# Narrow expert groups of a mixture-of-experts stage: 16 unsplit weight units per group replaced by split ones, with 15 of the subtractions given to GpSimd

## The chip, the cores and the metric

One core of a Trainium2 chip. Times are microseconds (us) on the device. PE is TensorE, DVE VectorE, ACT ScalarE, POOL GpSimd, SP the queue that issues the weight loads. The runs of the kernel before took 1250.78 us (median of three, 1250.56 to 1251.48).

## The reference, cut to what matters

One encoder layer for 256 tokens of width 2048, in float32: an input projection, a long convolution and a spatial gating unit, an output projection, and then a hierarchical mixture of experts. The change concerns the last part alone. There are 4 groups of 4 experts; each token is sent to one group and to two experts inside it.

```python
p_grp = jax.nn.softmax(hf @ w_rg + b_rg, axis=-1)
grp = jnp.argmax(p_grp, axis=-1)
...
top_v, top_i = lax.top_k(le, TOP_K_INNER)
wts = p_sel * jax.nn.softmax(top_v, axis=-1)
...
act = jax.nn.silu(jnp.einsum('bsd,edf->bsef', h, w_gate)) * jnp.einsum('bsd,edf->bsef', h, w_up)
return jnp.einsum('bsef,efd->bsd', act * comb[..., None], w_down)
```

`w_gate` and `w_up` are 16 experts of 2048 x 512, `w_down` 16 of 512 x 2048.

## The kernel before, in words

A float32 product is made of products of rounded parts. A weight block W is copied to a tile of type float32r, which rounds it (`w_hi`, ScalarE, line 420), and the remainder W - w_hi is made by a subtraction (`w_lo`, VectorE, line 791). The activations are split in the same way. TensorE multiplies hi by hi, lo by hi and hi by lo (lines 1843, 1845, 1848).

Weights come in units of 512 KB: two blocks of 128 x 512, so 128 partitions x 1024 numbers. An expert has 24: 8 of w_gate, 8 of w_up, 8 of w_down. A group has 96, in the order gate and up of expert 0 (units 0 to 15), then for e = 1, 2, 3 gate and up of expert e and down of expert e - 1, and at last down of expert 3. So units 16 to 39, 40 to 63 and 64 to 87 are three equal rounds of 16 units of gate and up and 8 of down. SP loads the units in that order into a ring of 16 raw slots (`load_m`, line 275): the load of unit u waits until the slot of unit u - 16 has been read. `w_hi` and `w_lo` are rings of 4 slots (`SPLIT`): ScalarE may write the slot only when PE has done the unit that used it last (`unit_done`).

The four groups run one after the other and are of two kinds (`KINDS = [3, 2, 3, 2]`). The first and third take up to 128 tokens and make three products per block, six matmuls a unit. The second and fourth, the narrow ones, take up to 64 tokens: the hi and lo parts of the activations lie side by side in one tile of 128 columns, so two products per block do, four matmuls a unit, and the two halves of the result are added afterwards by small matmuls with a folded identity (`act_transpose`, line 1887).

In a narrow group two units of each eight of gate and up (`WHOLE = [5, 6]`), 16 of 96, are not split at all. PE multiplies the raw float32 block by an unrounded copy of the activations, `x_whole` (line 1837); this waits for the load alone, and neither ScalarE nor VectorE touch the unit. The copy is made by ScalarE when the tokens are gathered (line 645). Since such units use no split slot, `split_of`, `slot_user` and `split_count` renumber the others.

```python
if u in whole_units(p):
    pe.wait_ge(ld[u % RAW_M], loaded_m(i, u))
    for j, k in ks:
        last = mm(bank[0:HALF, dst], x_whole[:, k - UK * WHOLE[0]], slot_m(u)[:, j], start=False, stop=False)
```

The order of work is written out by hand. Each engine walks through the units of a group and runs extra steps ("hooks") behind given units. VectorE's, beside the subtractions: the additions of the group before into `x_tok` behind units 7 to 14 (line 1300), the product of up with the routing weight (`prod`, line 1358), and for the folded activations two operations of 128 x 256 per expert (lines 1367, 1374). PE has the scatter matmuls of the group before behind units 3 to 10, the folded sums, and near the end of a group the gather of the tokens of the next. GpSimd does five small powers for the norms (`rstd`, line 394) and nothing else.

Of the kernel before, what the change touches and what calls it, by code (L numbers as in the profile page):

```python
# [33 lines left out]
P = 128  # L34
L = 256
# [29 lines left out]

HALF = CAP // 2
KINDS = [3, 2, 3, 2]
WHOLE = [5, 6]
NATIVE = [[GATE_AT[e] + 8 * h + u for e in range(PER) for h in range(2) for u in WHOLE] if kind == 2 else []
          for kind in KINDS]  # L70
AHEAD = [sum(len(n) for n in NATIVE[:p]) for p in range(GROUPS + 1)]
FOLDED = [PER * KINDS[:p].count(2) for p in range(GROUPS)]
GENERAL = GROUPS

# [5 lines left out]
    return isinstance(value, int) and value <= bound  # L80


def whole_units(p):

    return NATIVE[p] if p < GROUPS else []


def split_of(p, u):

    return u - sum(1 for n in whole_units(p) if n < u)  # L90


def slot_user(p, u):

    k = split_of(p, u) - SPLIT
    if k < 0:
        return k
    return next(w for w in range(u) if w not in whole_units(p) and split_of(p, w) == k)


def build(nc, x, w_in, w_hy_out, w_sg_out, w_out, w_gate, w_up, w_down, b_in, filt_w3, hy_skip,
# [4 lines left out]
    with ctx:  # L106
# [3 lines left out]
        def sem(name):  # L110
            return ctx.enter_context(nc.semaphore(name))

        def region(name, words, *layouts):
# [9 lines left out]
        w_hi = sb("w_hi", [P, SPLIT, UK, N], F32R)  # L123
        w_lo = sb("w_lo", [P, SPLIT, UK, N], F32R)
        mid_hi = sb("mid_hi", [P, CT * L], F32R)
        (mid_lo,), (x_whole,) = region(
            "region_m", CT * L,
            [("mid_lo", [P, CT * L], F32R)],
            [("x_whole", [P, UK * max(len(WHOLE), 1), HALF], F32)])
        (feat_hi, feat_lo), (raw_more,) = region(  # L130
            "region_f", 2 * KD * L,
            [("feat_hi", [P, KD * L], F32R), ("feat_lo", [P, KD * L], F32R)],
# [63 lines left out]


        ld = [sem(f"weights_loaded_{i}") for i in range(RAW_M)]
        hi_done, lo_done, unit_done = sem("hi_done"), sem("lo_done"), sem("unit_done")
        x_in = [sem(f"x_in_{c}") for c in range(D // N)]  # L200
        bias_in = [sem("bias_in_0"), sem("bias_in_1")]
        S = {n: sem(n) for n in (
# [22 lines left out]
        def loaded_m(i, u):  # L225

            before_m = M8 if u % RAW_M < RAW else 0
            return 16 * (96 // RAW_M) * i + 16 * (before_m + u // RAW_M + 1)

        def split_count(i8, p, u):  # L230

            return 8 * i8 + split_of(p, u) + 1 - AHEAD[p]

        class Order:

# [31 lines left out]
        def _(sp):  # L267
# [6 lines left out]

            def load_m(i8, p, u, src):

                if u - RAW_M in whole_units(p):
                    sp.wait_ge(unit_done, 8 * i8 + (u - RAW_M + 1))
                else:
                    sp.wait_ge(lo_done, split_count(i8, p, u - RAW_M))  # L280
                if u < RAW:

                    sp.wait_ge(lo_done, 8 * M8 - RAW + u + 1)
                elif u == RAW:

                    sp.wait_ge(unit_done, 8 * M8)
                s = u % RAW_M
                sp.dma_start(slot_m(u), src).then_inc(ld[s], 16)
# [98 lines left out]
        @block.gpsimd  # L387
        def _(pool):
            pool.memset(minus_half[:], -0.5).then_inc(S["half_in"], 1)
            pool.wait_ge(S["half_in"], 1)  # L390
            for n, (k, cols) in enumerate(((0, slice(0, TB)), (1, slice(0, TB)), (2, slice(0, 1)), (2, slice(1, 2)),
                                           (3, slice(0, TB)))):
                pool.wait_ge(S["var_ready"], n + 1)
                pool.tensor_tensor(rstd[:, k, cols], var[:, k, cols], minus_half[:, cols],
                                   ALU.pow).then_inc(S["rstd_ready"], 1)
# [3 lines left out]
        def _(act):  # L399
# [14 lines left out]
            def splits_m(i8, i, p, lo_, hi_, hooks={}):  # L414

                for u in range(lo_, hi_):
                    if u not in whole_units(p):
                        act.wait_ge(ld[u % RAW_M], loaded_m(i, u))
                        act.wait_ge(unit_done, 8 * i8 + (slot_user(p, u) + 1))
                        nc.scalar.activation(w_hi[:, split_of(p, u) % SPLIT], slot_m(u), ACT.Copy).then_inc(hi_done, 1)  # L420
                    for f in hooks.get(u, ()):
                        f()

# [213 lines left out]
            def gather_evac(n, q, src, kind):  # L637

                act.wait_ge(S["ga_mm"], 4 * n + q + 1)
                if kind == 2:  # L640
                    got = bank[:, src].rearrange("p (k s) -> p k s", k=4)
                    for kk in range(4):
                        k = 4 * q + kk
                        if k // UK in WHOLE:
                            nc.scalar.activation(x_whole[:, UK * WHOLE.index(k // UK) + k % UK], got[:, kk, 0:HALF],
                                                 ACT.Copy)
                    nc.scalar.activation(xg_hi[:, 4 * q:4 * q + 4, 0:HALF], got[:, :, 0:HALF],
                                         ACT.Copy).then_inc(S["ga_hi"], 1)
                    return
                nc.scalar.activation(mid_hi[:, q * N:(q + 1) * N], bank[:, src], ACT.Copy).then_inc(S["ga_hi"], 1)  # L650
# [120 lines left out]
        def _(dve):  # L771
# [13 lines left out]
            def splits_m(i8, p, lo_, hi_, hooks={}):  # L785

                for u in range(lo_, hi_):
                    if u not in whole_units(p):
                        dve.wait_ge(hi_done, split_count(i8, p, u))
                        s = split_of(p, u) % SPLIT  # L790
                        V.tensor_tensor(w_lo[:, s], slot_m(u), w_hi[:, s], ALU.subtract).then_inc(lo_done, 1)  # L791
                    for f in hooks.get(u, ()):
                        f()
# [662 lines left out]
        def _(pe):  # L1456
# [366 lines left out]
            def group(i8, i, p, first, last):  # L1823
# [5 lines left out]
                def products(u0, n, hi, lo, dst, start, stop, k0=0):  # L1829

                    for u in range(u0, u0 + n):
                        ks = [(j, k0 + UK * (u - u0) + j) for j in range(UK)]
                        opens, closes = start and u == u0, stop and u == u0 + n - 1
                        if u in whole_units(p):
                            pe.wait_ge(ld[u % RAW_M], loaded_m(i, u))
                            for j, k in ks:
                                last = mm(bank[0:HALF, dst], x_whole[:, k - UK * WHOLE[0]], slot_m(u)[:, j],  # L1837
                                          start=False, stop=False)
                        else:
                            s = split_of(p, u) % SPLIT  # L1840
                            pe.wait_ge(hi_done, split_count(i8, p, u))
                            for j, k in ks:
                                mm(bank[:, dst], hi[:, k], w_hi[:, s, j], start=opens and j == 0, stop=False)  # L1843
                                if kind == 3:
                                    mm(bank[:, dst], lo[:, k], w_hi[:, s, j], start=False, stop=False)  # L1845
                            pe.wait_ge(lo_done, split_count(i8, p, u))
                            for j, k in ks:
                                last = mm(bank[:, dst], hi[:, k], w_lo[:, s, j], start=False,  # L1848
                                          stop=closes and j == UK - 1)
                        last.then_inc(unit_done, 1)  # L1850
                        for f in hooks.get(u, ()):
                            f()
# [204 lines left out]
```

## Time and profile before

| | us |
|---|---|
| median of three runs | 1250.78 |
| the profiled execution | 1250.74 |
| its span | 1248.9 |
| first narrow group, about | 823 to 950 |
| second narrow group, about | 1098 to 1218 |
| busy: PE, DVE, ACT, POOL | 1212.9, 923.0, 704.9, 5.6 |

The span is the time from the first to the last instruction. Busy time is the sum of an engine's instructions; matmuls are pipelined, and their ends are modelled. A row of the timeline has the start, the time from there to the end of the last of so many equal instructions, engine, line, operation and tiles. The granted clock of TensorE is 1.00 of full speed, its upper level, in all of the narrow groups.

### The profile page before, as it was taken

The page shows a single profiled execution, that of the slowest core. Times are in us where ns is not written, and L with a number is a line of the kernel's source. Part 1 is how long each engine was busy: PE and PEld are TensorE (multiplying, and loading weights), DVE is VectorE, ACT ScalarE, POOL GpSimd, SP SyncE. Part 2 cuts the span into 40 slices and gives each one's busy share as a digit, 9 for nine tenths or more (in the row PEclk, how much of TensorE's full clock was granted, in tenths as well). Part 3 has the DMA queues.
Part 4 walks back from the last instruction along what each step waited for, and adds up shares of the span by engine and source line. Part 5 has one row for each costly group of instructions (what it writes and reads, how often), then busy time and mean ns, then how long its engine had stood idle before and what let it go on. Part 6 is the DMA issues. An engine that isn't in the chain of part 4 may idle for free.

```text
span 1248.9 us, 15743 instructions
## 1 busy us (share of the span) xinstructions
PE 1212.9 (97%) x5430; PEld 943.3 (76%) x5430; DVE 923.0 (74%) x1056; ACT 704.9 (56%) x806; POOL 5.6 (0%) x10
## 2 busy tenths in 40 slices
PE   7999999999999999999999999999999999999994
PEld 6788888767877788888888778875668888866563
DVE  4657767568868765556545999787889999787876
ACT  4654454543433344444435877675777777666765
POOL 0000000000000000000000000000000000000000
PEclk9999999999999999999999999999999999999998
DMA  9586665654454476677555999979999999899992
GB/s 327 189 294 177 195 174 165 216 153 146 146 180 143 143 222 192 200 253 250 187 170 195 356 333 386 373 274 359 386 387 387 387 385 381 314 322 356 386 387 80
DMA packets 169997, 329.54 MB, mean 264 GB/s; under 512 B 11484, under 2 KB 12221, under 8 KB 169410
## 3 DMA queue, kind: packets, MB, share of 16 engines
q1 hardware_dynamic: 164704, 319.85, 74.4%
q10 hardware_dynamic: 5218, 8.74, 2.1%
q8 instruction: 40, 0.66, 0.2%
q14 instruction: 35, 0.29, 0.1%
HBM read 326.46 MB, written 2.10 MB: 263 GB/s over the span
## 4 chain that ended last, share of the span: by engine, by line
PE 87%; DVE 9%; ACT 2%; issue 1%; DMA 0%; DVEq 0%; ACTq 0%
PE bank L1470 15%; PE bank L1471 15%; PE bank L1477 15%; PE bank L1848 10%; PE bank L1843 10%; DVE w_lo L791 5%; PE bank L1845 5%; PE bank L1837 5%; PE bank L1596 2%; PE bank L1804 2%; ACT w_hi L420 1%; PE bank L1614 1%; PE bank L1887 1%; PE bank L1588 1%; PE bank L1818 1%
## 5 line engine op out<-in xcount | busy, mean ns | idle before, releaser
L780 DVE TENSOR_TENSOR w_lo<-raw,w_hi 128x1024 fp32r<-128x1024 f32 x212 | 257.2, 1223 | 178.6 <-ACT w_hi L406 176.6
L406 ACT ACTIVATE w_hi<-raw 128x1024 fp32r<-128x1024 f32 x212 | 223.5, 1058 | 256.6 <-PE bank L1477 256.3
L1470 PE MATMUL bank<-w_hi,feat_hi 128*128 128x512 f32 x632 | 254.5, 403 | 2.5 <-ACT w_hi L406 2.5
L1471 PE MATMUL bank<-w_hi,feat_lo 128*128 128x512 f32 x632 | 247.2, 391 | 0.0
L791 DVE TENSOR_TENSOR w_lo<-raw_more,w_hi 128x1024 fp32r<-128x1024 f32 x176 | 210.3, 1221 | 34.1 <-ACT w_hi L420 28.2
L791 DVE TENSOR_TENSOR w_lo<-raw,w_hi 128x1024 fp32r<-128x1024 f32 x172 | 205.1, 1221 | 30.3 <-ACT w_hi L420 23.7
L420 ACT ACTIVATE w_hi<-raw_more 128x1024 fp32r<-128x1024 f32 x176 | 182.3, 1056 | 69.1 <-PE bank L1848 67.4
L420 ACT ACTIVATE w_hi<-raw 128x1024 fp32r<-128x1024 f32 x172 | 178.7, 1057 | 63.2 <-PE bank L1848 62.0
L1477 PE MATMUL bank<-w_lo,feat_hi 128*128 128x512 f32 x632 | 169.8, 391 | 0.0
L1843 PE MATMUL bank<-w_hi,mid_hi 128*128 128x512 f32 x448 | 162.7, 398 | 0.0
L1848 PE MATMUL bank<-w_lo,mid_hi 128*128 128x512 f32 x448 | 142.0, 398 | 3.3 <-DVE w_lo L791 3.3
L1470 PEld LDWEIGHTS bank<-w_hi,feat_hi 128*128 128x128 f32 x632 | 119.3, 189 | 30.0 <-issue 3.6
L1471 PEld LDWEIGHTS bank<-w_hi,feat_lo 128*128 128x128 f32 x632 | 119.3, 189 | 26.6 <-issue 2.9
L1477 PEld LDWEIGHTS bank<-w_lo,feat_hi 128*128 128x128 f32 x632 | 119.2, 189 | 25.1
L1848 PEld LDWEIGHTS bank<-w_lo,mid_hi 128*128 128x128 f32 x448 | 81.6, 188 | 30.7 <-DVE w_lo L791 14.9
L1843 PEld LDWEIGHTS bank<-w_hi,mid_hi 128*128 128x128 f32 x448 | 82.5, 188 | 27.7 <-issue 6.8
L1845 PE MATMUL bank<-w_hi,mid_lo 128*128 128x512 f32 x256 | 99.8, 390 | 0.0
L1843 PE MATMUL bank<-w_hi,act_hi 128*128 128x512 f32 x256 | 92.0, 400 | 0.6 <-DVE act_hi L1374 0.6
L1848 PE MATMUL bank<-w_lo,act_hi 128*128 128x512 f32 x256 | 81.5, 400 | 1.1 <-DVE w_lo L791 1.1
L1848 PEld LDWEIGHTS bank<-w_lo,act_hi 128*128 128x128 f32 x256 | 46.9, 189 | 17.2 <-DVE w_lo L791 8.3
L1843 PEld LDWEIGHTS bank<-w_hi,act_hi 128*128 128x128 f32 x256 | 48.1, 190 | 10.6 <-DVE act_hi L1374 1.1
L1845 PEld LDWEIGHTS bank<-w_hi,mid_lo 128*128 128x128 f32 x256 | 48.1, 188 | 9.8
(260 smaller groups left out, 1212.9 us busy)
## 6 DMA issues: line engine op xcount, KB each, us to landing
raw<-in_w_in SPq DMA_DIRECT2D x144, 512.0 KB, 4.3
raw<-in_w_gate SPq DMA_DIRECT2D x96, 512.0 KB, 6.9
raw_more<-in_w_up SPq DMA_DIRECT2D x96, 512.0 KB, 6.3
raw<-in_w_down SPq DMA_DIRECT2D x64, 512.0 KB, 7.5
raw_more<-in_w_down SPq DMA_DIRECT2D x64, 512.0 KB, 8.7
raw<-in_w_out SPq DMA_DIRECT2D x32, 512.0 KB, 4.5
raw_more<-in_w_gate SPq DMA_DIRECT2D x32, 512.0 KB, 6.7
raw<-in_w_up SPq DMA_DIRECT2D x32, 512.0 KB, 7.3
```

Source lines behind the costliest of these rows:

```text
L406: nc.scalar.activation(w_hi[:, u % SPLIT], raw[:, u % RAW], ACT.Copy).then_inc(hi_done, 1)
L420: nc.scalar.activation(w_hi[:, split_of(p, u) % SPLIT], slot_m(u), ACT.Copy).then_inc(hi_done, 1)
L780: V.tensor_tensor(w_lo[:, u % SPLIT], slot(u), w_hi[:, u % SPLIT], ALU.subtract).then_inc(lo_done, 1)
L791: V.tensor_tensor(w_lo[:, s], slot_m(u), w_hi[:, s], ALU.subtract).then_inc(lo_done, 1)
L1470: mm(acc[b], hi[:, k, cols], w_hi[:, s, j], start=first and j == 0, stop=False)
L1471: mm(acc[b], lo[:, k, cols], w_hi[:, s, j], start=False, stop=False)
L1477: last = mm(acc[b], hi[:, k, cols], w_lo[:, s, j], start=False, stop=final and j == UK - 1)
L1596: last = mm(bank[:, 4 + 2 * f + b], dft_f[:, b, f * P:(f + 1) * P], rhs[b], start=True, stop=True)
L1837: last = mm(bank[0:HALF, dst], x_whole[:, k - UK * WHOLE[0]], slot_m(u)[:, j], start=False, stop=False)
L1843: mm(bank[:, dst], hi[:, k], w_hi[:, s, j], start=opens and j == 0, stop=False)
L1845: mm(bank[:, dst], lo[:, k], w_hi[:, s, j], start=False, stop=False)
L1848: last = mm(bank[:, dst], hi[:, k], w_lo[:, s, j], start=False, stop=closes and j == UK - 1)
```

## The change

All units of the narrow groups are split, and `x_whole` is gone. In each eight units of gate and up, units 1 and 5 (`POOLED_IN_EIGHT`) have their subtraction done by GpSimd instead of VectorE, with a semaphore of its own, `lo_pooled`; unit 1 of a group is left to VectorE, so 15 of a group are pooled. PE waits for `lo_pooled` before the last two matmuls of such a unit, and SP waits for it before it loads into that unit's raw slot. The pooled subtractions stand in GpSimd's queue before its last power.

```diff
-WHOLE = [5, 6]
-NATIVE = [[GATE_AT[e] + 8 * h + u for e in range(PER) for h in range(2) for u in WHOLE] if kind == 2 else []
-          for kind in KINDS]
-AHEAD = [sum(len(n) for n in NATIVE[:p]) for p in range(GROUPS + 1)]
+POOLED_IN_EIGHT = [1, 5]
+POOLED = [[GATE_AT[e] + 8 * h + u for e in range(PER) for h in range(2) for u in POOLED_IN_EIGHT if GATE_AT[e] + 8 * h + u >= SPLIT]
+          if kind == 2 else [] for kind in KINDS]
+AHEAD = [sum(len(n) for n in POOLED[:p]) for p in range(GROUPS + 1)]
...
+def pooled(p):
+
+    return POOLED[p] if p < GROUPS else []
+
+
+def pooled_count(p, u):
+
+    return AHEAD[p] + sum(1 for n in pooled(p) if n <= u)
+
+
+def lo_count(i8, p, u):
+
+    return 8 * i8 + u + 1 - pooled_count(p, u)
...
-                if u - RAW_M in whole_units(p):
-                    sp.wait_ge(unit_done, 8 * i8 + (u - RAW_M + 1))
+                if u >= RAW_M and u - RAW_M in pooled(p):
+                    sp.wait_ge(lo_pooled, pooled_count(p, u - RAW_M))
+                elif u >= RAW_M:
+                    sp.wait_ge(lo_done, lo_count(i8, p, u - RAW_M))
                 else:
-                    sp.wait_ge(lo_done, split_count(i8, p, u - RAW_M))
+                    sp.wait_ge(lo_done, 8 * i8 - (RAW_M - 1) + u - AHEAD[p])
...
+                if n == 4:
+                    for p in range(GROUPS):
+                        for u in pooled(p):
+                            pool.wait_ge(hi_done, 8 * (M8 + 12 * p) + u + 1)
+                            pool.tensor_tensor(w_lo[:, u % SPLIT], slot_m(u), w_hi[:, u % SPLIT],
+                                               ALU.subtract).then_inc(lo_pooled, 1)
...
-                    if u not in whole_units(p):
-                        act.wait_ge(ld[u % RAW_M], loaded_m(i, u))
-                        act.wait_ge(unit_done, 8 * i8 + (slot_user(p, u) + 1))
-                        nc.scalar.activation(w_hi[:, split_of(p, u) % SPLIT], slot_m(u), ACT.Copy).then_inc(hi_done, 1)
+                    act.wait_ge(ld[u % RAW_M], loaded_m(i, u))
+                    act.wait_ge(unit_done, 8 * i8 + (u - SPLIT + 1))
+                    nc.scalar.activation(w_hi[:, u % SPLIT], slot_m(u), ACT.Copy).then_inc(hi_done, 1)
...
-                    for kk in range(4):
-                        k = 4 * q + kk
-                        if k // UK in WHOLE:
-                            nc.scalar.activation(x_whole[:, UK * WHOLE.index(k // UK) + k % UK], got[:, kk, 0:HALF],
-                                                 ACT.Copy)
...
-                    if u not in whole_units(p):
-                        dve.wait_ge(hi_done, split_count(i8, p, u))
-                        s = split_of(p, u) % SPLIT
+                    if u not in pooled(p):
+                        dve.wait_ge(hi_done, 8 * i8 + u + 1)
+                        s = u % SPLIT
                         V.tensor_tensor(w_lo[:, s], slot_m(u), w_hi[:, s], ALU.subtract).then_inc(lo_done, 1)
...
-                        if u in whole_units(p):
-                            pe.wait_ge(ld[u % RAW_M], loaded_m(i, u))
-                            for j, k in ks:
-                                last = mm(bank[0:HALF, dst], x_whole[:, k - UK * WHOLE[0]], slot_m(u)[:, j],
-                                          start=False, stop=False)
+                        s = u % SPLIT
+                        pe.wait_ge(hi_done, 8 * i8 + u + 1)
+                        for j, k in ks:
+                            mm(bank[:, dst], hi[:, k], w_hi[:, s, j], start=opens and j == 0, stop=False)
+                            if kind == 3:
+                                mm(bank[:, dst], lo[:, k], w_hi[:, s, j], start=False, stop=False)
+                        if u in pooled(p):
+                            pe.wait_ge(lo_pooled, pooled_count(p, u))
                         else:
...
+                            pe.wait_ge(lo_done, lo_count(i8, p, u))
+                        for j, k in ks:
+                            last = mm(bank[:, dst], hi[:, k], w_lo[:, s, j], start=False,
+                                      stop=closes and j == UK - 1)
```

## Rows read from the trace of the kernel before

**Rows 1.** The page, busy time, share of span and instructions of each engine

```profile
PE 1212.9 (97%) x5430; PEld 943.3 (76%) x5430; DVE 923.0 (74%) x1056; ACT 704.9 (56%) x806; POOL 5.6 (0%) x10
```

**Rows 2.** Chain of waits, both narrow groups: start, us, what, matmuls

```profile
847.66 3.58 PE bank L1837 x8
...
857.37 3.58 PE bank L1837 x8
...
887.18 3.58 PE bank L1837 x8
...
891.89 1.73 PE bank L1887 x16
...
917.40 3.58 PE bank L1837 x8
...
1132.30 3.58 PE bank L1837 x8
...
1191.95 3.58 PE bank L1837 x8
```

**Rows 3.** Timeline of PE, from 895 us

```profile
895.34 0.62 PE L1843 MATMUL bank<-w_hi,mid_hi 128*128 128x512 f32 x2
...
896.25 0.61 PE L1843 MATMUL bank<-w_hi,mid_hi 128*128 128x512 f32 x2
...
898.16 3.65 PE L1837 MATMUL bank<-raw,x_whole 128*64 128x512 f32 x8
```

**Rows 4.** Groups of instructions, 823 to 950: count, busy us, mean ns, idle before

```profile
L791 DVE TENSOR_TENSOR w_lo<-raw,w_hi 128x1024 fp32r<-128x1024 f32 x40 | 47.1, 1218 | 10.0 <-ACT w_hi L420 10.0
L1358 DVE TENSOR_SCALAR prod<-bank,combg 128x512 f32<-128x512 f32 x4 | 3.0, 745 | 0.0
L1374 DVE TENSOR_TENSOR act_hi<-skip_m,act_hi 128x256 fp32r<-128x256 f32 x4 | 1.7, 417 | 0.0
L420 ACT ACTIVATE w_hi<-raw 128x1024 fp32r<-128x1024 f32 x40 | 40.9, 1053 | 17.1 <-PE bank L1848 16.5
```

**Rows 5.** Timeline of DVE, from 910.8 us

```profile
910.86 6.89 DVE L791 TENSOR_TENSOR w_lo<-raw,w_hi 128x1024 fp32r<-128x1024 f32 x6
```

**Rows 6.** Timelines of DVE and POOL, around POOL's powers

```profile
38.51 1.22 DVE L780 TENSOR_TENSOR w_lo<-raw,w_hi 128x1024 fp32r<-128x1024 f32 x1
38.76 1.53 POOL L394 TENSOR_TENSOR rstd<-var,minus_half 128x2 f32<-128x2 f32 x1 [37.91 <-DVE var L797]
...
115.57 1.22 DVE L780 TENSOR_TENSOR w_lo<-raw,w_hi 128x1024 fp32r<-128x1024 f32 x1
115.74 1.60 POOL L394 TENSOR_TENSOR rstd<-var,minus_half 128x2 f32<-128x2 f32 x1 [75.45 <-DVE var L846]
...
665.98 0.55 POOL L394 TENSOR_TENSOR rstd<-var,minus_half 128x1 f32<-128x1 f32 x1 [548.64 <-DVE var L1116]
...
1239.35 0.69 DVE L1334 TENSOR_TENSOR wide<-x_tok,gl_row 128x512 f32<-128x512 f32 x1
1239.52 1.07 POOL L394 TENSOR_TENSOR rstd<-var,minus_half 128x2 f32<-128x2 f32 x1 [565.21 <-DVE var L797]
```

**Rows 7.** Timeline of DVE, 832 to 852 us, start of the first narrow group

```profile
831.61 2.35 DVE L791 TENSOR_TENSOR w_lo<-raw,w_hi 128x1024 fp32r<-128x1024 f32 x2
...
846.47 1.22 DVE L791 TENSOR_TENSOR w_lo<-raw_more,w_hi 128x1024 fp32r<-128x1024 f32 x1
```

**Rows 8.** Windows: span, busy of PE, PEld, DVE, ACT, POOL, clock, DMA share, GB/s

```profile
830.00:860.00 30.00, 29.43 (x102) 16.62 (x102) 25.68 (x28) 17.52 (x19) 0.00 (x0) 1.00 0.90 316
860.00:940.00 80.00, 79.30 (x328) 50.54 (x327) 63.48 (x64) 54.77 (x60) 0.00 (x0) 1.00 1.05 387
1110.00:1140.00 30.00, 29.61 (x112) 17.37 (x110) 22.96 (x24) 14.06 (x16) 0.00 (x0) 1.00 0.89 325
```

**Rows 9.** Waits of SP, 823 to 950: us in total, times, longest

```profile
SPq L288 <- PE bank L1837: 23.3, 12, 4.6
```

**Rows 10.** The tile x_whole: duration ns min/median/max, first and last start

```profile
L645 ACT ACTIVATE x_whole<-bank x8: 218/224/232, 815.7 to 1096.6; 128x64 f32<-128x64 f32 x8
```

More of the change, by code:

```diff
@@ L80, in static_le @@
     return isinstance(value, int) and value <= bound
[L83 to L98, printed above, removed]
+def pooled(p):
[4 more added lines that the diff above has]
+    return 8 * i8 + u + 1 - pooled_count(p, u)
 def build(nc, x, w_in, w_hy_out, w_sg_out, w_out, w_gate, w_up, w_down, b_in, filt_w3, hy_skip,
@@ L125, in build @@
         mid_hi = sb("mid_hi", [P, CT * L], F32R)
[L126 to L129, printed above, removed]
+        mid_lo = sb("mid_lo", [P, CT * L], F32R)
         (feat_hi, feat_lo), (raw_more,) = region(
@@ L198, in build @@
         ld = [sem(f"weights_loaded_{i}") for i in range(RAW_M)]
-        hi_done, lo_done, unit_done = sem("hi_done"), sem("lo_done"), sem("unit_done")
+        hi_done, lo_done, unit_done, lo_pooled = sem("hi_done"), sem("lo_done"), sem("unit_done"), sem("lo_pooled")
         x_in = [sem(f"x_in_{c}") for c in range(D // N)]
@@ L228, in loaded_m @@
             return 16 * (96 // RAW_M) * i + 16 * (before_m + u // RAW_M + 1)
-        def split_count(i8, p, u):
-            return 8 * i8 + split_of(p, u) + 1 - AHEAD[p]
         class Order:
@@ L1833, in products @@
                         opens, closes = start and u == u0, stop and u == u0 + n - 1
-                        if u in whole_units(p):
-                            pe.wait_ge(ld[u % RAW_M], loaded_m(i, u))
-                            for j, k in ks:
-                                last = mm(bank[0:HALF, dst], x_whole[:, k - UK * WHOLE[0]], slot_m(u)[:, j],
-                                          start=False, stop=False)
-                        else:
[L1840 to L1849, printed above, removed]
+                        s = u % SPLIT
[6 more added lines that the diff above has]
+                            pe.wait_ge(lo_pooled, pooled_count(p, u))
+                        else:
+                            pe.wait_ge(lo_done, lo_count(i8, p, u))
+                        for j, k in ks:
+                            last = mm(bank[:, dst], hi[:, k], w_lo[:, s, j], start=False,
+                                      stop=closes and j == UK - 1)
                         last.then_inc(unit_done, 1)
```

## The prediction

> **What bounds the kernel now.** I read the page's busy times first, then the chain of waits, then the timelines of the narrow groups. PE is marked busy for 97% of the span, which by itself says little, as ends of matmuls are modelled; POOL has 5.6 us of work in all [rows 1]. The chain shows each narrow group as a beat: the cluster of two unsplit units takes 3.58 us and comes back at the same place of the next expert after 29.8 us (857.37 to 887.18) and 30.2 us (887.18 to 917.40) in the first narrow group, and twice in 59.65 us in the second [rows 2]. So one expert, 24 units, costs about 30.0 us. Two engines share that beat. In the eight units of w_down, DVE subtracts without a gap, six in 6.89 us, which is 1.135 us from start to start (the last lasts 1.22) [rows 5]; eight are 9.1 us, and the product behind them adds 0.745 less 0.08 of overlap [rows 4], so 9.75 us. The other 16 units (gate and up) then have 30.0 - 9.75 = 20.25 us. There PE is late: four unsplit units are 7.16 us [rows 2], twelve split ones at 0.91 us (895.34 to 896.25) are 10.9 us [rows 3], the summing matmuls of L1887 1.73 us [rows 2], 19.8 us together. DVE needs less there, and it is found waiting for ScalarE's w_hi, which waits for a slot that PE frees.
>
> Weight transfers are hidden by a small margin. From 860 to 940 us the DMA engines move 387 GB/s [rows 8]; a unit is 524,288 bytes, so 1.355 us, and 24 units 32.5 us. That is more than 30.0: the group lives on units that the sixteen raw slots hold in advance.
>
> **The change part by part.** Removed from PE: 16 unsplit units per narrow group at 1.79 us, replaced by 16 split ones at 0.91, so 14 us of PE per group. PE's 16 units then need 14.5 + 1.73 = 16.2 us, and ScalarE's 24 copies of w_hi at 1.053 us 25.3 us per expert [rows 4]. Neither is late any more if something else takes longer than that; what is, follows. Also removed: the copies into x_whole, 8 of 0.22 us over both groups [rows 10]; ScalarE is waiting for PE's gather there, so I count nothing, and at most 0.9 us a group. DVE keeps 20 subtractions for each of the last three experts, as before (12 in gate and up, 8 in down). In the first 16 units it gets one more: three units are pooled (5, 9, 13) where four were unsplit (5, 6, 13, 14).
>
> Added: 15 POOL subtractions of 128x1024 per group. Two things have to be known of them: how long one takes, and whether DVE subtracts meanwhile.
>
> The second can be read. POOL's own `pow` on one column took 0.55 us when DVE had no subtraction running (665.98). Three others were issued while DVE was inside an operation that reads two SBUF tiles: they ended at 40.29, 117.34 and 1240.59, and the DVE operations at 39.73, 116.79 and 1240.04. That is 0.55 to 0.56 us later in each of the three, whatever was left of the DVE operation: 0.98, 1.05 and 0.52 us [rows 6]. POOL stood still until DVE's instruction was over and then took its 0.55 us. These rows do not show the reverse, a DVE subtraction held up by POOL, because a `pow` of two columns reads almost nothing.
>
> The Trainium skill, SBUF — State Buffer, section "Who interferes with whom", says that the two engines share one pair of SBUF ports, and that a VectorE instruction with two SBUF inputs and a GpSimd instruction that reads SBUF exclude each other for a whole instruction, whichever came first; it speaks against this change. By the rows alone POOL's work could still run beside DVE's, 1240.4 us (the first rival); by the rule it is added to it, as in the sum below.
>
> I take it as added, in both directions, since an engine that must wait for an instruction's end does so for something that it then holds itself. Bounds: nothing of POOL's time falls on DVE, or all.
>
> How long one takes: the nearest row below is DVE's subtraction of the same tiles, 1.22 us [rows 4]; above, two operands read one after the other at ScalarE's 1.053 us each plus the longest POOL row, 1.60 us: 3.7 us [rows 4, 6]. I take 2.11 us, the two passes alone, as the 0.55 us of a `pow` includes the pow. At both hand-overs the 0.08 us is lost by which DVE's subtractions overlap now, so one pooled unit costs the common resource 2.27 us. The Trainium skill, GPSIMD Engine Reference, section 3.1, gives 4497 ns for a two-input add of 2048 elements; half of it, 2.25 us, is an estimate by that page, and the sum below would be 1272.5 us by it.
>
> Sum, gate and up of an expert: 12 x 1.135 + 4 x 2.27 + the two DVE operations of the folded product, 0.417 less 0.08 each [rows 4], = 13.62 + 9.08 + 0.68 = 23.4 us against 20.25 now: 3.1 us more. PE's 16.2 us and ScalarE's share lie inside it. Who gets the ports first does not change this: with four split slots DVE can be three units ahead and must then let POOL in, 3 x 1.135 + 2.27 us per four units either way. Down stays at 9.75. Three experts: 9.4 us per group.
>
> The first expert's 16 units run beside the last scatter of the group before. DVE ends unit 4 at 832.83 (831.61 and 1.22) and unit 15 at 847.69 [rows 7], but PE is held by the cluster from 847.66 to 851.24 [rows 2] and, with 0.91 for the unit and the change-over, ends unit 15 only near 852.3. After the change: eight subtractions (9.08), three pooled units (6.81), and of the eight additions into x_tok, which read one SBUF tile, four that lie outside POOL's time, 0.6 us each (2.4): 851.1, and PE 0.6 us behind it, 851.7. That is 0.6 us less.
>
> Per group 9.4 - 0.6 = 8.8 us, for two 17.6. The wide group between them and the tail get it as a shift. The profiled execution took 1250.74 us (span 1248.9), the median of the runs is 1250.78; the sum is made on the former: 1250.74 + 17.6 = 1268.3 us.
>
> The other queues: SP waited 23.3 us in 12 waits of the first narrow group for unsplit matmuls before it could reload a slot [rows 9]; it now waits for POOL, which is done before PE is. An expert of 33.1 us is slower than its 32.5 us of transfers, so they stay hidden. The last `pow` of rstd is queued behind the 30 subtractions, the last of which ends some 15 us before it: nothing.
>
> **The rivals.** (1) POOL does not hold DVE up. Gate and up fall to some 17 us, and the transfers are late: they can be moved forward only by what they miss of 387 GB/s in the first part of each narrow group, 30 x (387 - 316)/387 = 5.5 us from 830 and 30 x (387 - 325)/387 = 4.8 us from 1110 [rows 8]. 1250.7 - 10.3 = 1240.4 us, faster than before. It decides if DVE's subtractions keep their 1.135 us spacing while POOL is busy. For it: POOL's waiting alone is shown. Against: see above. (2) The ports exclude each other, but POOL is quick. A pooled unit at 1.75 us gives 13.62 + 7.0 + 0.68 = 21.3, so 3 x 1.05 - 2.2 = 1 us a group: 1252.7; at the lower end (1.22 + 0.16) gate and up are 19.8 us and the sum 1241. (3) POOL is slow. 2.8 us a unit adds 30 x 0.53 = 16 us: 1284; at the upper end (3.86) it is 1316. (4) The pooling never happens beside anything, POOL being starved until DVE runs dry: same sum, as said.
>
> **How the numbers follow.** This kernel's runs can tell a change of about 0.2% from none. I give the forecast 0.70 with its own range 1257 to 1284 (pooled unit 1.9 to 2.8 us), rival 3 beyond that 0.11, rival 1 with the quick end of rival 2 0.13, the middle of rival 2 0.06. Faster 0.13, within 0.2% 0.06, slower 0.81. The range for 8 in 10 is 1249 to 1288; the bounds of the unknown price alone would reach from 1241 to 1316.
>
> **What would show it.** Right: POOL subtractions of about 2.1 us or more where no DVE subtraction runs, holes of about that size between DVE's subtractions, an expert of some 33 us, DMA below 387 GB/s in the narrow groups. PE's unsplit line is gone and PE waits for w_lo. Wrong: DVE subtractions inside POOL's, 1.135 us apart; a beat of 32.5 us or less with DMA full; or a first expert that loses as much as the others.

## The result and the profile after

The changed kernel takes 1285.61 us (median of four runs, 1281.22 to 1286.54) against 1251.07 (1250.56 to 1251.48) beside it: a ratio of 1.0269, 95% interval 1.0256 to 1.0282. It is slower by 34.5 us, where 17.6 was forecast. The profiled execution took 1286.5, its span is 1284.7.

First the page: the row of engines (against [rows 1]), then the granted clock in 40 slices, and two groups of instructions.

```profile
PE 1207.5 (94%) x5430; PEld 960.4 (75%) x5430; DVE 963.0 (75%) x1058; ACT 738.2 (57%) x830; POOL 96.8 (8%) x40
...
PEclk9999999999999999999999999988999999989997
...
L1837 PE MATMUL bank<-w_lo,mid_hi 128*128 128x512 f32 x512 | 172.0, 418 | 34.2 <-POOL w_lo L389 24.5
...
L389 POOL TENSOR_TENSOR w_lo<-raw,w_hi 128x1024 fp32r<-128x1024 f32 x14 | 42.7, 3047 | 389.1 <-ACT w_hi L417 389.1
```

DVE makes 81 subtractions in a narrow group instead of 80, and yet is busy 40 us longer in all; POOL is by 91 us; and the lo matmuls (line 1837 is now theirs; the unsplit ones of [rows 2] are gone) wait for POOL. The windows of [rows 8] show the wider picture (span, busy of PE, PEld, DVE, ACT, POOL, clock, DMA share, GB/s):

```profile
830.00:860.00 30.00, 24.43 (x93) 16.80 (x91) 28.74 (x24) 20.66 (x22) 13.43 (x5) 0.94 0.93 311
860.00:940.00 80.00, 65.63 (x259) 47.12 (x260) 61.98 (x53) 55.42 (x58) 31.52 (x9) 0.91 0.96 344
1110.00:1140.00 30.00, 25.96 (x108) 20.06 (x107) 26.27 (x25) 19.32 (x23) 5.57 (x2) 0.89 0.91 312
```

From 860 to 940 us PE and DMA do less per microsecond than before: 259 matmuls in the 80 us where there were 328, and 344 GB/s for 387. (ACT, which now copies 24 units an expert instead of 20, keeps its 55 us of work.) The transfers have slack, so they are not the bound. The clock is below 1.00 in all three.

DVE's timeline from 884 us, against [rows 5], with POOL's over the same time in the second fence and PE's in the third (start, duration, engine, and in brackets the idle time ahead with what ended it):

```profile
884.04 2.34 DVE L783 TENSOR_TENSOR w_lo<-raw,w_hi 128x1024 fp32r<-128x1024 f32 x2
886.31 4.61 DVE L783 TENSOR_TENSOR w_lo<-raw_more,w_hi 128x1024 fp32r<-128x1024 f32 x4
897.29 2.93 DVE L783 TENSOR_TENSOR w_lo<-raw_more,w_hi 128x1024 fp32r<-128x1024 f32 x2 [6.37 <-ACT w_hi L417]
900.45 1.23 DVE L783 TENSOR_TENSOR w_lo<-raw,w_hi 128x1024 fp32r<-128x1024 f32 x1 [0.22 <-ACT w_hi L417]
902.34 4.91 DVE L783 TENSOR_TENSOR w_lo<-raw,w_hi 128x1024 fp32r<-128x1024 f32 x3 [0.67 <-ACT w_hi L417]
```

```profile
886.14 6.98 POOL L389 TENSOR_TENSOR w_lo<-raw_more,w_hi 128x1024 fp32r<-128x1024 f32 x1 [12.06 <-ACT w_hi L417]
895.63 2.38 POOL L389 TENSOR_TENSOR w_lo<-raw_more,w_hi 128x1024 fp32r<-128x1024 f32 x1 [2.51 <-ACT w_hi L417]
901.44 2.46 POOL L389 TENSOR_TENSOR w_lo<-raw,w_hi 128x1024 fp32r<-128x1024 f32 x1 [3.43 <-ACT w_hi L417]
907.65 2.38 POOL L389 TENSOR_TENSOR w_lo<-raw,w_hi 128x1024 fp32r<-128x1024 f32 x1 [3.76 <-ACT w_hi L417]
922.47 6.99 POOL L389 TENSOR_TENSOR w_lo<-raw,w_hi 128x1024 fp32r<-128x1024 f32 x1 [12.44 <-ACT w_hi L417]
...
1180.04 6.98 POOL L389 TENSOR_TENSOR w_lo<-raw_more,w_hi 128x1024 fp32r<-128x1024 f32 x1 [12.06 <-ACT w_hi L417]
```

```profile
888.13 0.62 PE L1829 MATMUL bank<-w_hi,mid_hi 128*128 128x512 f32 x2
893.18 1.22 PE L1837 MATMUL bank<-w_lo,mid_hi 128*128 128x512 f32 x2 [4.42 <-POOL w_lo L389]
894.20 1.05 PE L1829 MATMUL bank<-w_hi,mid_hi 128*128 128x512 f32 x2
895.05 1.05 PE L1837 MATMUL bank<-w_lo,mid_hi 128*128 128x512 f32 x2
```

Three things stand in these rows. A POOL subtraction alone takes 2.38 us (907.65). A DVE subtraction that starts while POOL works does not advance: POOL's at 901.44 ends at 903.90, the first of DVE's three at 902.34 only 1.08 us after that, and the three take 4.91 us where three alone would take 3.5. And the operation at 886.14 lasts 6.98 us: it is ready at 886.14, DVE goes through four more subtractions from 886.31 to 890.92, and POOL ends 2.20 us behind the last, at 893.12. Below, such a POOL operation is said to be passed over. PE meanwhile stands for 4.42 us and comes back with a pair of matmuls in 1.05 us instead of 0.62 [rows 3]. In the next 2.5 us neither DVE nor POOL subtracts: both wait for ACT's next w_hi, and that waits for a slot which PE frees.

The time between PE's ends of the units named, worked out from the traces in us, shows where it went. The column "DVE makes all" is the kernel of the first experiment, in which DVE makes all remainders.

| stretch (units) | before | after | DVE makes all | after less before | forecast |
|---|---|---|---|---|---|
| first narrow group, 4 to 15 | 18.5 | 19.1 | 17.0 | +0.6 | -0.6 |
| 15 to 39 | 29.1 | 34.3 | 30.4 | +5.2 | +3.1 |
| 39 to 63 | 30.2 | 36.3 | 30.2 | +6.1 | +3.1 |
| 63 to 79 | 21.5 | 25.1 | 19.7 | +3.6 | +3.1 |
| 79 to 95 | 24.1 | 25.4 | 25.4 | +1.3 | 0 |
| second narrow group, 4 to 15 | 18.5 | 21.3 | 17.0 | +2.8 | -0.6 |
| 15 to 39 | 29.1 | 34.3 | 30.4 | +5.1 | +3.1 |
| 39 to 63 | 29.8 | 35.8 | 29.7 | +6.0 | +3.1 |
| 63 to 79 | 21.4 | 24.3 | 19.8 | +2.9 | +3.1 |
| 79 to the end | 41.2 | 43.5 | 43.8 | +2.3 | 0 |

The differences add up to 35.9; the spans differ by 35.8, and the forecast column adds up to 17.4.

### The profile page after: what moved, and what is told of

It reads as the page before. It is cut to its first block, busy times and chain, and to the rows that moved or that the text cites. A ratio compares the mean times of both kernels' runs of the same rounds, so it can differ in the third digit from the quotient of the medians.

```text
span 1284.7 us, 15831 instructions
## 1 busy us (share of the span) xinstructions
PE 1207.5 (94%) x5430; PEld 960.4 (75%) x5430; DVE 963.0 (75%) x1058; ACT 738.2 (57%) x830; POOL 96.8 (8%) x40
## 4 chain that ended last, share of the span: by engine, by line
PE 79%; DVE 14%; ACT 3%; issue 2%; POOL 2%; DMA 0%; DVEq 0%; ACTq 0%
PE bank L1462 14%; PE bank L1463 14%; PE bank L1469 14%; DVE w_lo L783 10%; PE bank L1837 9%; PE bank L1829 9%; PE bank L1831 5%; PE bank L1588 2%; ACT w_hi L417 2%; POOL w_lo L389 2%; PE bank L1796 1%; PE bank L1876 1%; PE bank L1606 1%; PE bank L1580 1%; PE bank L1810 1%
## 5 line engine op out<-in xcount | busy, mean ns | idle before, releaser
L772 DVE TENSOR_TENSOR w_lo<-raw,w_hi 128x1024 fp32r<-128x1024 f32 x212 | 257.2, 1223 | 178.6 <-ACT w_hi L404 176.7
L404 ACT ACTIVATE w_hi<-raw 128x1024 fp32r<-128x1024 f32 x212 | 223.4, 1058 | 256.6 <-PE bank L1469 256.3
L783 DVE TENSOR_TENSOR w_lo<-raw_more,w_hi 128x1024 fp32r<-128x1024 f32 x176 | 226.1, 1311 | 37.1 <-ACT w_hi L417 30.9
L417 ACT ACTIVATE w_hi<-raw_more 128x1024 fp32r<-128x1024 f32 x192 | 200.3, 1058 | 84.0 <-PE bank L1837 82.7
L783 DVE TENSOR_TENSOR w_lo<-raw,w_hi 128x1024 fp32r<-128x1024 f32 x174 | 228.8, 1345 | 23.6 <-ACT w_hi L417 16.9
L417 ACT ACTIVATE w_hi<-raw 128x1024 fp32r<-128x1024 f32 x188 | 196.4, 1059 | 55.5 <-PE bank L1837 53.9
L1837 PE MATMUL bank<-w_lo,mid_hi 128*128 128x512 f32 x512 | 172.0, 418 | 34.2 <-POOL w_lo L389 24.5
L1829 PE MATMUL bank<-w_hi,mid_hi 128*128 128x512 f32 x512 | 188.2, 409 | 0.0
L1837 PEld LDWEIGHTS bank<-w_lo,mid_hi 128*128 128x128 f32 x512 | 97.0, 198 | 72.3 <-POOL w_lo L389 30.5
L1829 PEld LDWEIGHTS bank<-w_hi,mid_hi 128*128 128x128 f32 x512 | 100.3, 197 | 22.1 <-issue 0.3
L389 POOL TENSOR_TENSOR w_lo<-raw,w_hi 128x1024 fp32r<-128x1024 f32 x14 | 42.7, 3047 | 389.1 <-ACT w_hi L417 389.1
L392 POOL TENSOR_TENSOR rstd<-var,minus_half 128x2 f32<-128x2 f32 (+1 forms) x5 | 5.3, 1059 | 706.2 <-DVE var L1108 555.9
```

The lines of the kernel that those rows point to most:

```text
L389: pool.tensor_tensor(w_lo[:, u % SPLIT], slot_m(u), w_hi[:, u % SPLIT], ALU.subtract).then_inc(lo_pooled, 1)
L404: nc.scalar.activation(w_hi[:, u % SPLIT], raw[:, u % RAW], ACT.Copy).then_inc(hi_done, 1)
L417: nc.scalar.activation(w_hi[:, u % SPLIT], slot_m(u), ACT.Copy).then_inc(hi_done, 1)
L772: V.tensor_tensor(w_lo[:, u % SPLIT], slot(u), w_hi[:, u % SPLIT], ALU.subtract).then_inc(lo_done, 1)
```

## The experiments

**Is it the sharing, and in both directions?** Three kernels: POOL's remainders given to DVE; the same with 15 idle POOL subtractions per narrow group beside it; the same with 15 POOL memsets.

```diff
-POOLED_IN_EIGHT = [1, 5]
+POOLED_IN_EIGHT = []
```

> All units split, and VectorE makes all the remainders (nothing is pooled). Theory A (POOL and DVE exclude each other for a whole instruction, and the loss of the change lies in that and in what follows from it): an expert is then 24 x 1.135 + 1.34 = 28.6 us of DVE against 30.0 in the kernel before, and the gain is capped by the transfers, so 1239 to 1244 us, faster than both. Theory B (the loss comes from splitting the 16 units at all, by ScalarE, the split slots or DVE): at least 1260 us.

```diff
-POOLED_IN_EIGHT = [1, 5]
+POOLED_IN_EIGHT = []
...
+pool.tensor_tensor(mid_lo[:, at:at + UK * N], wide[:, 0:UK * N], wide[:, UK * N:2 * UK * N], ALU.subtract).then_inc(lo_pooled, 1)
```

> As the run in which VectorE makes all remainders, and POOL beside it makes 15 subtractions of 128 x 1024 per narrow group of tiles that lie still, into a tile that nobody reads; nothing on the path waits for them. Theory A: each holds DVE up when it gets the ports, at most 30 x 2.27 = 68 us more, less what falls into DVE's idle time; if DVE always goes first, as little as 5 us; DVE's subtractions have means over 1.25 us in the narrow groups. Theory C: the time of the run without them within 0.2%, DVE's mean 1.22.

```diff
-POOLED_IN_EIGHT = [1, 5]
+POOLED_IN_EIGHT = []
...
+pool.memset(mid_lo[:, at:at + UK * N].bitcast(F32), 0.0).then_inc(lo_pooled, 1)
```

> The same with 15 POOL memsets of 128 x 1024 per narrow group in place of the subtractions: POOL writes as much and reads nothing. Theory A as the ports for reading: no hold, the time of the run in which VectorE makes all remainders within 0.2%. If any POOL instruction excludes DVE: slower by about the memsets' durations, as with the idle subtractions.

Measured: 1249.49 us without POOL (ratio to before 0.9988, 0.9979 to 0.9998), 1306.05 with its idle subtractions (1.0442, 1.0424 to 1.0459), 1249.80 with its memsets (0.9995, 0.9985 to 1.0004). The groups of instructions from 823 to 950 us give DVE's subtractions, first alone and then beside the idle subtractions, from either half of the raw slots (`raw`, `raw_more`); the third and fourth fences are POOL's groups in the two idle kernels (busy, mean ns).

```profile
L783 DVE TENSOR_TENSOR w_lo<-raw,w_hi 128x1024 fp32r<-128x1024 f32 x48 | 56.0, 1224 | 2.4 <-ACT w_hi L417 2.4
L783 DVE TENSOR_TENSOR w_lo<-raw_more,w_hi 128x1024 fp32r<-128x1024 f32 x46 | 54.5, 1224 | 3.1 <-ACT w_hi L417 3.0
```

```profile
L789 DVE TENSOR_TENSOR w_lo<-raw_more,w_hi 128x1024 fp32r<-128x1024 f32 x39 | 63.0, 1659 | 1.5 <-ACT w_hi L423 1.2
L789 DVE TENSOR_TENSOR w_lo<-raw,w_hi 128x1024 fp32r<-128x1024 f32 x40 | 54.5, 1420 | 0.1
```

```profile
L396 POOL TENSOR_TENSOR mid_lo<-wide 128x1024 fp32r<-128x1024 f32 x30 | 163.9, 5486 | 420.4 <-ACT w_hi L423 413.9 <-PE bank L1846 6.4
```

```profile
L396 POOL MEMSET mid_lo<- 128x1024 f32 x30 | 28.7, 956 | 498.1 <-ACT w_hi L423 498.1
```

No engine is found waiting for one of the 30 idle subtractions (DVE checks for them only before it writes the next group's mid_lo, at 965.27, when the last of the first fifteen is done at 955.61, and at the very end), and they cost 56.6 us, 1.89 each, because DVE's own grow from 1224 ns (1218 in [rows 4]) to means of 1659 and 1420. The time is lost where they run: each stretch of the table from unit 4 to unit 79 is 5.0 to 7.8 us longer than with DVE alone. The same number of memsets, which read no SBUF tile, cost nothing that can be told. So a subtraction on POOL stops DVE's, and POOL's mere activity does not.

The first of the three missed its expectation, 1239 to 1244: it is hardly faster than before. Its DVE timeline shows why (one round, from unit 52):

```profile
895.20 1.22 DVE L783 TENSOR_TENSOR w_lo<-raw,w_hi 128x1024 fp32r<-128x1024 f32 x1 [0.16 <-ACT w_hi L417]
896.90 1.23 DVE L783 TENSOR_TENSOR w_lo<-raw,w_hi 128x1024 fp32r<-128x1024 f32 x1 [0.48 <-ACT w_hi L417]
...
899.89 1.23 DVE L783 TENSOR_TENSOR w_lo<-raw,w_hi 128x1024 fp32r<-128x1024 f32 x1 [0.30 <-ACT w_hi L417]
...
907.70 0.48 DVE L1145 TENSOR_SCALAR perm<-slots,posi 128x128 f32<-128x128 f32 x2
```

Around the folded sums DVE waits three times for w_hi, 0.94 us together, and among the units of w_down it has two small operations that I had left out. The whole round takes 30.2 us where 28.6 was expected; gate and up, from the end of the subtraction of unit 15, 39 or 63 to that of unit 31, 55 or 79, take 19.7 to 20.4 us, not the 18.84 of sixteen subtractions and the folded product. So splitting the 16 units is free, and not a gain; all that the change costs is POOL's.

**Does the order of the two engines matter?** DVE is made to wait for POOL's remainder before it goes on to the next unit; the same is done with one pooled unit in eight instead of two, with and without the wait; and at last with two, in the three passed-over places alone.

```diff
 if u not in pooled(p):
+    if u >= SPLIT and u - 1 in pooled(p):
+        dve.wait_ge(lo_pooled, pooled_count(p, u - 1))
```

> The changed kernel, but VectorE waits for a pooled unit's remainder before it subtracts the next unit's, so it cannot keep POOL waiting. Theory A with starvation (DVE's queue of ready subtractions goes ahead of POOL, the pooled unit comes up to 7 us late, PE stands idle and comes back at half clock): no POOL instruction over 3.6 us, granted clock above 0.99, about 1272 us (12 x 1.135 + 4 x 2.4 + 0.68 = 23.9 us in gate and up). Theory A without a price of starvation (the sum of the port times is all): unchanged, 1284 to 1288. Theory C (POOL is merely slow and does not hold DVE): slower, above 1290, as DVE now idles 2.4 us at every pooled unit.

```diff
-POOLED_IN_EIGHT = [1, 5]
+POOLED_IN_EIGHT = [5]
```

> The changed kernel with one pooled unit in eight (16 in all instead of 30), the others on VectorE. Theory A (each subtraction moved from DVE to POOL adds 2.27 - 1.135 us to the ports that they share): 16 x 1.135 = 18 us above the kernel with all remainders on VectorE, 1266 to 1270. If the loss came from single events of starvation and not from each moved subtraction: nearer to 1255 or, if every pooled unit starves, to 1280.

```diff
-POOLED_IN_EIGHT = [1, 5]
+POOLED_IN_EIGHT = [5]
...
+    if u >= SPLIT and u - 1 in pooled(p):
+        dve.wait_ge(lo_pooled, pooled_count(p, u - 1))
```

> One pooled unit in eight (16 in all), and VectorE waits for a pooled unit's remainder before it subtracts the next one's. Theory A, now in two parts: the ports' price, 16 x (2.27 - 1.135) = 18 us above the kernel with all remainders on VectorE, and the rest that one pooled unit in eight loses (another 18 us) by POOL being passed over for up to four subtractions. With the order set only the first part is left: 1265 to 1270 us, no POOL instruction over 3.7 us. If a pooled unit costs about the same however it is ordered (the hand-over through ScalarE, POOL and PE is the price): 1281 to 1287.

```diff
 if u not in pooled(p):
+    if (p, u - 1) in ((1, 41), (1, 65), (3, 41)):
+        dve.wait_ge(lo_pooled, pooled_count(p, u - 1))
```

> The changed kernel, with one more wait of DVE in three places only: before it subtracts unit 42 or 66 of the first narrow group, or unit 42 of the second, it waits for GpSimd's remainder of the unit before. These are the three units in which GpSimd was passed over for 7 us. Theory (being passed over is a cost of its own): the round of these units falls to what it is with the wait everywhere, 36.3 to 33.5 and 35.8 to 33.1, and the third round of the first group 25.1 to 24.6, so 6.0 us in all: 1285.6 - 6.0 = 1279.6 us; the three operations take about 3.6 us instead of 6.98, and the granted clock behind them is 1.00. Rival A (the time lost there is given back later by DVE, which is ahead): 1284 to 1287. Rival B (the other waits did as much): it lands at the time with the wait everywhere, 1281.6, within 0.7.

By the prediction's price, moving one subtraction from DVE to POOL should cost 2.27 - 1.135 = 1.135 us of the shared resource. Against the kernel in which DVE makes all (1249.49):

| kernel | on POOL | passed over (about 7 us) | median | more | at 1.135 each |
|---|---|---|---|---|---|
| one in eight, DVE waits | 16 | 0 | 1267.36 | 17.9 | 18.2 |
| one in eight | 16 | 4 | 1285.86 | 36.4 | 18.2 |
| two in eight, from unit 16 (below) | 24 | 3 | 1279.04 | 29.6 | 27.2 |
| two in eight, DVE waits | 30 | 0 | 1281.59 | 32.1 | 34.1 |
| two in eight, three waits | 30 | 0 | 1281.00 | 31.5 | 34.1 |
| two in eight (the change) | 30 | 3 | 1285.61 | 36.1 | 34.1 |

The first two kernels of this part missed what was expected of them, by some 10 and 16 us. Where POOL is let in at the next boundary, the port price is the whole cost, within 2.6 us. Where it is passed over, one pooled unit in eight is as dear as two. Four passed-over units cost 18.5 us there, 4.6 each; the four stretches that hold them are 4.0 to 5.4 us shorter with the wait. Part of that is the clock, whose mean is 0.980 without the wait and 0.989 with it; how much was not measured. This is POOL's operation and then DVE's timeline in the kernel with one in eight, and POOL's with the wait:

```profile
889.34 6.99 POOL L389 TENSOR_TENSOR w_lo<-raw_more,w_hi 128x1024 fp32r<-128x1024 f32 x1 [16.59 <-ACT w_hi L417]
```

```profile
892.92 1.21 DVE L783 TENSOR_TENSOR w_lo<-raw,w_hi 128x1024 fp32r<-128x1024 f32 x1
898.79 1.23 DVE L783 TENSOR_TENSOR w_lo<-raw,w_hi 128x1024 fp32r<-128x1024 f32 x1 [4.66 <-ACT w_hi L417]
```

```profile
889.05 3.62 POOL L389 TENSOR_TENSOR w_lo<-raw_more,w_hi 128x1024 fp32r<-128x1024 f32 x1 [16.76 <-ACT w_hi L417]
```

POOL ends at 896.33 and DVE starts again at 898.79: for 2.46 us nobody subtracts, as PE, which has just been released, must first free slots. In the change itself part of this is not lost: the next pooled unit falls into the hole (895.63 above). There the wait in all places saves 4.0 us and in the three places 4.6 (3.6 against the repeat below), rival B's number, and not the 6.0 of the theory. In the trace with three waits the three stretches that hold them are 1.4, 0.7 and 1.2 us shorter, 3.3 together, and the clock behind them is 0.89, not the 1.00 that was expected; stretches with no wait in them move as much (-1.5, -1.5 and +1.9 us).

**What does the half clock cost?** PE multiplies by w_hi again before it waits for a pooled unit, so as not to stand still: in every pooled unit, and then in the three passed-over ones alone; the repeated products are added to the bank, so these two kernels no longer compute the reference. The changed kernel is also run once more, with no edit.

```diff
 if u in pooled(p):
+    for r in range(10 if u in (41, 65) else 4):
+        for j, k in ks:
+            mm(bank[:, dst], hi[:, k], w_hi[:, s, j], start=False, stop=False)
     pe.wait_ge(lo_pooled, pooled_count(p, u))
```

> The changed kernel; ahead of each wait for a pooled remainder PE repeats the unit's two hi matmuls 4 times (10 times in units 41 and 65), so it stands idle for less, and the products are no longer the reference's. Theory A with the clock (half clock after PE's idle stretches slows three units each time by 0.8 us, while ScalarE waits for them): granted clock above 0.99 in the narrow groups and 1276 to 1281 us. Without a price of the clock: 1284 to 1288, the clock alone up.

```diff
 if u in pooled(p):
+    for r in range(9 if (p, u) in ((1, 41), (1, 65), (3, 41)) else 0):
+        for j, k in ks:
+            mm(bank[:, dst], hi[:, k], w_hi[:, s, j], start=False, stop=False)
     pe.wait_ge(lo_pooled, pooled_count(p, u))
```

> The changed kernel; PE repeats the two hi matmuls 9 times (18 matmuls, 4.1 us) only ahead of the waits in units 41 and 65 of the first narrow group and 41 of the second, where POOL needs 7 us and PE stands idle for over 4; the products are no longer the reference's. If the half clock after these three idle stretches has a price (three units at 1.71 instead of 0.91 us, 2.4 us at most each): granted clock up in those stretches and 1279 to 1283 us. Without a price: 1284 to 1288.

> The changed kernel once more, unaltered, for a second trace and more times: its four runs went from 1281.2 to 1286.5 with mean granted clocks from 0.985 to 0.979. Theory (the three passed-over units are fixed by the order of the instructions, and the scatter is where the clock falls): three GpSimd operations of about 7 us at the same units again, times between 1281 and 1287, and in a trace of about 1281 us one or two of the stretches at half clock missing that stand in the first trace (1130 to 1138 us, the start of the second narrow group). Rival (whether GpSimd is passed over is chance): other units, or another number of them, in the faster runs.

Filler everywhere: 1289.79 us, a miss, for where PE is on time it delays PE itself (one remainder is done at 842.36, and the filler ahead of the matmuls that use it runs from 845.14 to 847.15). Filler in three places: 1280.89, 4.7 us less than the change. The repeat: 1284.57 (1281.15 to 1286.86), with GpSimd passed over at the same three units for 6.99, 7.00 and 6.99 us. Windows of the change, behind a passed-over unit and at the start of the second narrow group (0.77 is the clock), and then of the filler in three places:

```profile
890.00:905.00 15.00, 11.82 (x48) 9.81 (x49) 7.74 (x6) 7.27 (x8) 7.96 (x3) 0.77 0.89 313
...
1125.00:1140.00 15.00, 11.13 (x36) 7.83 (x35) 12.69 (x11) 6.57 (x8) 4.20 (x2) 0.77 0.85 289
```

```profile
890.00:905.00 15.00, 13.78 (x65) 10.28 (x64) 9.82 (x7) 7.63 (x8) 8.45 (x3) 1.00 0.90 318
...
1125.00:1140.00 15.00, 10.44 (x41) 7.11 (x40) 13.98 (x13) 7.70 (x9) 5.61 (x3) 1.00 0.91 315
```

The filler does keep the upper level, 2.4 GHz, where it stands, yet the two rounds 39 to 63 gain only 0.8 and 0.6 us by it. Most of the 4.7 us is elsewhere, in the second group, with no filler: units 4 to 15 take 19.2 us instead of 21.3, and units 63 to 79 take 22.7 instead of 24.3. In units 4 to 15 PE waits about as long in both traces (2.18 us, then 1.32 or 1.60), and the clock falls in one and not in the other. The nine runs of the changed kernel say the same: 1281.2 to 1281.8 us at a mean clock of 0.985 and 0.984, 1284.6 and 1284.7 at 0.981, 1286.2 to 1286.9 at 0.979. Up to 5.7 us from one run to the next thus go with the clock. At 0.985 the change (1281.2) is 0.8 us slower than with DVE's wait everywhere (1280.42 us in its trace, at 0.985), and at 0.984 (1281.8) as much slower than with three waits (1281.0). That the repeat's slower runs have the same stretches was seen (its trace, 1286.86 us, has 0.77 from 1125 to 1140 too); what a run of 1281 us leaves out was not, as no such run was traced.

**Do the first units cost what the others do?** Units 5, 9 and 13 go back to DVE.

```diff
-POOLED = [[... if GATE_AT[e] + 8 * h + u >= SPLIT]
+POOLED = [[... if GATE_AT[e] + 8 * h + u >= 16]
```

> The changed kernel, but units 5, 9 and 13 of each narrow group are subtracted by DVE, so that GpSimd makes 12 remainders per group, all behind unit 15. Theory (each remainder moved to GpSimd costs what it takes there less what it took DVE, 1.135 us, in the first units as elsewhere): six fewer are 6.8 us, 1285.6 - 6.8 = 1278.8 us, and units 5 to 15 take about 17.0 us on PE in both groups, as with no pooled unit at all, instead of 19.2 and 21.3. The sum of the prediction would have it that the three pooled units hardly cost anything there (17.9 against 17.0): 2 x 0.9 = 1.8 us, 1283.8. Rival (the long first full expert is a consequence of the slow start, since the ring of slots enters it late): another 2 us a group go, 1274.6.

1279.04 us (1277.75 to 1279.37): 6.6 us less than the change, 5.5 less than its repeat on the same chip. PE's units 4 to 15 take 17.0 us in both groups, as with DVE alone. The next full expert stays at 34.2 and 34.4, so a late start of the ring is not what makes it long; that rival falls.

**A version that beats both.** The kernel before, with one unsplit unit in eight instead of two, and no POOL.

```diff
-WHOLE = [5, 6]
+WHOLE = [5]
```

> The kernel before with one unsplit unit in eight of gate and up instead of two, POOL as before. In the kernel before PE is late in gate and up (19.8 of 20.25 us), with all units split on VectorE DVE is (16 x 1.135 + 0.68 and about 1 us of waits). Theory A (each engine is late by turns, the transfers have some 10 us to give): DVE 14 x 1.135 + 1.7 = 17.6, PE 12.7 + 3.6 + 1.7 = 18.0 us, two less than either, 1240 to 1245 us. Theory B (the transfers or the chain through the four slots set the beat of 30 us): within 0.2% of the kernel before.

1240.30 us (1239.87 to 1240.39), ratio 0.9913 (0.9899 to 0.9926), as expected. Its windows, against [rows 8]:

```profile
830.00:860.00 30.00, 29.33 (x112) 18.32 (x110) 28.49 (x31) 20.54 (x23) 0.00 (x0) 1.00 0.93 331
860.00:940.00 80.00, 78.74 (x351) 55.03 (x351) 73.24 (x75) 63.43 (x72) 0.00 (x0) 1.00 1.05 387
1110.00:1140.00 30.00, 29.64 (x121) 19.80 (x121) 27.04 (x28) 21.71 (x25) 0.00 (x0) 1.00 0.99 361
```

With eight unsplit units a group instead of sixteen PE has less to do, and DVE still has room. The transfers run at 331 GB/s and more from the start, and the clock stays at its upper level.

## Why the prediction was right or wrong

The sign and the mechanism held, the size did not: the range (1249 to 1288) holds 1285.6, the forecast's own range (1257 to 1284) does not. That the wider one holds it is luck: its upper end was kept for a slower POOL, and POOL is not slower. Against the forecast's column the table has 10.3 us more in the six stretches from unit 15 to 79, 4.6 in the first units and 3.6 in the ends of the groups.

- *POOL's work is added to DVE's, in both directions*: shown, by the idle subtractions. The Trainium skill, SBUF — State Buffer, section "Who interferes with whom", says that the two exclude each other for a whole instruction, and the 56.6 us agree. Rival 1 falls.
- *2.27 us a pooled unit*: held; 2.20 us behind DVE and 2.38 alone, and 17.9 us for 16 units where this price gives 18.2. Rival 2 falls, and rival 3 too, although its time comes near: POOL's mean of 3.05 us is waiting, not work. The Trainium skill's 2.25 us, estimated from GPSIMD Engine Reference, section 3.1, lies between the two rows.
- *Gate and up of an expert at 23.4 us*: failed. They take 24.2 to 25.9 from the end of one DVE subtraction (unit 15, 39 or 63) to that of another (31, 55, 79), and two things are in it. DVE's part was summed without its waits (18.84 for 19.7 to 20.4, seen in the kernel without POOL); with 4 x 1.135 on top that makes 24.2 to 24.9. The rest stands where POOL is passed over: 25.9, 25.1 and 25.7, and with DVE's wait 23.1, 24.6 and 23.0.
- *"Who gets the ports first does not change this"*, and rival 4's "same sum": failed. It costs 18.5 us with one unit in eight. DVE does run three units ahead and then lets POOL in, as the prediction said; it missed that PE by then waits for the oldest unit, that every slot behind it is full, and that the two engines then have nothing to subtract. In the change itself the price is 3.6 to 4.6 us, and not to be told from that of the clock.
- *The first 16 units, -0.6 us*: failed, by 4.6 us over both groups; six units moved back give 5.5 to 6.6. The prediction let four of DVE's eight additions into x_tok pass while POOL works, and gave DVE no wait for w_hi. In the trace three of eight pass in each group (837.08 is one), so 0.6 us more is left, and outside POOL's time DVE waits for w_hi 0.5 us in the first group and 2.3 us in the second. These waits come through PE: DVE takes its instructions in order, and the addition that PE's scatter needs stands behind a subtraction that POOL holds up. The four subtractions at 830.32 take 6.84 us instead of 4.6, and PE stands for 2.18 us. In the second group the lower clock comes on top (21.3 us there, 19.2 at the upper level in the kernel with filler in three places). DVE's timeline of the change, against [rows 7], and PE's:

```profile
830.32 6.84 DVE L783 TENSOR_TENSOR w_lo<-raw,w_hi 128x1024 fp32r<-128x1024 f32 x4
837.08 0.68 DVE L1292 TENSOR_TENSOR x_tok<-bank,x_tok 128x512 f32<-128x512 f32 x1
```

```profile
837.90 0.77 PE L1810 MATMUL bank<-y_hi,perm_t 128*128 128x512 f32 x1 [2.18 <-DVE x_tok L1292]
```

- *The rest is a shift*: nearly. The wide group between is. The ends of the narrow groups are 1.3 and 2.3 us longer, but so they are with DVE alone (1.3 and 2.6): this belongs to the split units, not to POOL. What makes the last stretch longer was not tried.
- *SP and the transfers are hidden*: held. SP waits 33.5 us for POOL in the first narrow group where it waited 23.3 for PE [rows 9], at a lower DMA share, and no engine is found waiting for a load in either narrow group.
- *x_whole's copies count for nothing* [rows 10]: not measured alone. The kernel with DVE alone also lacks them and is 1.4 us faster than before in the median.

The base counts too: the first full expert took 29.1 us before, not the 30.0 taken for all three, so 0.9 us a group of its +5.2 is there.

## What to carry to other kernels

Price work that is moved to an engine with a shared resource by what it takes there less what it took before, on top of a measured version without the move: 1.135 us a unit held within 2.6 us in the three versions in which POOL was not passed over. Before such a move, build the plain version, all on the one engine; here it showed that the step had nothing to win (1249.5), and its waits led to the version with one unsplit unit in eight, which is 11 us faster. If two engines share, look whether the one with a ready queue makes the other wait, as DVE did here for four subtractions at a time; an ordered version (DVE waits on purpose) was 18.5 us faster with one pooled unit in eight, and 4.0 with two.

## What the runs showed that was not expected

- A POOL subtraction that is ready can be passed over by four DVE subtractions, 6.98 to 7.00 us in all, in the same three places in both traces of the change. There the w_hi of each of DVE's four had come at least 0.3 us before the subtraction ahead ended. Where it came 0.25 us before or later (as at 1146.03, where POOL takes 3.35 us), POOL went first; but POOL also went first at 1221.47, though DVE's next w_hi was 2.5 us old, so this is no full rule, and its cause was not tried. The short powers of [rows 6] waited for one DVE operation only. The Trainium skill, SBUF — State Buffer, section "Who interferes with whom", has it that the order of issue decides who blocks; here POOL is ready at 886.14 and DVE's next starts at 886.31, and DVE goes first. DVE's second, whose w_hi came only at 887.20, goes first too. The measurement decides.
- POOL's memset of the same tile (0.956 us) does not slow DVE's subtractions (means of 1221 and 1222 ns beside it, 1224 without); its subtraction stops them.
- After 4.42 us without a matmul PE works at 1.2 GHz for the next units (a pair of matmuls in 1.05 us). Shorter waits, 2.18 and 1.32 us close together, brought the same in the trace of the change and not in that of the filler in three places, whose instructions are the same there, and with it 2.1 us.
